# Expert rows combined beside the experts, slot by slot, and scattered to their tokens, instead of in a stage of their own

## The chip, the cores and the metric

The kernel runs on one core of a Trainium2 chip. A core has TensorE (matrix products, into PSUM), VectorE, ScalarE, GpSimd and SyncE, each with its own instruction order, and 16 DMA engines that all queues share. The metric is the device time of one execution in microseconds (us). In rows, PE is TensorE's matmuls, PEld its weight loads, DVE VectorE, ACT ScalarE, POOL GpSimd, SP SyncE; a q behind the name (SPq) is the engine's sequencer, which issues DMAs.

## The reference, cut to what matters

The program computes one layer of a hybrid backbone on 2176 tokens (2048 latent, 128 context; D = 1024) in float32. Its last part is a mixture of 16 experts, top 2, with a residual and a final norm. `hf` is the normed and modulated input of the experts, `x` the residual stream, `ga2` a modulation vector, one for latent and one for context tokens:

```python
expert_idx = ...                       # two experts per token
gate = take_along_axis(scores, expert_idx, axis=1); gate = gate / sum(gate)
# rows sorted by expert, each expert's rows padded to blocks of 128
x_rows = concatenate([hf, zeros])[src_token].reshape(n_blocks, 128, D)
y_rows = (silu(xb @ w1[e]) * (xb @ w3[e])) @ w2[e]      # for each block
y = sum(y_rows[dest_of_assign].reshape(n_tok, 2, D) * gate[..., None], axis=1)
x = x + ga2 * y
out = x * rsqrt(mean(x * x) + 1e-6) * final_g           # final RMSNorm
```

## The kernel before, in words

Tokens lie in NT = 17 tiles of 128 rows, tile 16 being the context (LAT = 16). `stage_tokens`, `stage_scan` and `stage_merge` compute everything up to the expert input; they leave `h2` (expert input) and `x2` (residual) in HBM scratch. Then:

`stage_route` works on [128, 17, 16] tables. VectorE's chain of small operations finds both experts of each token, the row `dest` that each assignment has in the sorted order, both gates, and the block table `src` (which token stands in each row of each of NB = 49 blocks; empty rows point at token 0). The last operation on VectorE, the CAST to `src` (L2954), waits for 34 small matmuls.

`stage_experts` runs 49 blocks of 128 rows. GpSimd gathers a block's rows of `h2` by an indirect DMA into one of four buffers X (L3029), when the block three earlier has been transposed. TensorE transposes X (`rows`), multiplies by w1 and w3 of the block's expert (16 matmul records of up to 512 columns), transposes the activated block (`activated`) and multiplies by w2 (`down`). These are skewed: in step b stand up(b), activated(b-1), rows(b+1), down(b-1). ScalarE does the sigmoid, half of the transposed copy and half of the result's copy `yo`, and issues the store of the block to scratch `yr`; VectorE does the other halves, the two products and the copy aT. SP loads the weights of expert e when expert e-4's last block has ended, and, between the loads, the 17 tiles of `x2` into SBUF (L3021).

`stage_combine` follows when the experts have ended. For each of 17 token tiles GpSimd gathers the two result rows of every token out of `yr` by `dest` (L3219, two buffers), ScalarE scales the first by its gate (L3232), VectorE adds the second scaled (L3286), multiplies by ga2 (L3289) and adds x2 (L3291), ScalarE squares with a sum (L3246) and takes the root (L3236), VectorE the reciprocal (L3270) and the final product (L3273), and SP stores the tile.

The order on each engine is written out by hand; nothing schedules it. Engines wait on semaphores: `after(e, sem, t)` waits until operation t has been counted, `freed` until a buffer's t-th use has ended, `wait_ge` for a number. An engine waits in order: what stands behind a wait waits too.

Of the kernel before, what the change touches and what calls it, by code (L numbers as in the profile page):

```python
# [19 lines left out]
P = 128  # L20
# [2763 lines left out]
def stage_route(nc, io, scr, K):  # L2784


    with ExitStack() as ctx:
# [25 lines left out]
        in_pos = K["x2"][:, 0:5, :].rearrange("p a n -> p (a n)")[:, 0:2 * NT * P].rearrange("p (a n) -> p a n", n=P)  # L2813
        in_blk = K["x2"][:, 5:7, :].rearrange("p a n -> p (a n)")[:, 0:2 * NT * NB].rearrange("p (a n) -> p a n", n=NB)
# [6 lines left out]
        sig_ok, step_ok, cnt_ps, ones_ok = (sem("r_" + n) for n in ("sig_ok", "step_ok", "cnt_ps", "ones_ok"))  # L2821
# [10 lines left out]
        with nc.Block() as block:  # L2832
# [4 lines left out]

            @block.gpsimd
            def _(pool):
                nc.gpsimd.memset(ones[:, :], 1.0).then_inc(ones_ok, 1)  # L2840

# [19 lines left out]
            def _(dve):  # L2861
# [62 lines left out]
                then(v.tensor_tensor(in_blk, wide(blk[:, :], NB), over(iotab, 2 * NT), ALU.is_equal))  # L2924
# [13 lines left out]
                then(v.tensor_tensor(K["gate"][:, :, :], g12[:, :, :], over(grec[:, :], 2), ALU.mult))  # L2938
# [19 lines left out]
def stage_experts(nc, io, scr, K):  # L2958

    with ExitStack() as ctx:  # L2960
        def sb(name, shape):
# [5 lines left out]
        S = 4  # L2967
# [7 lines left out]
        yo = [sb(f"e_yo{i}", [P, D]) for i in range(2)]  # L2975
# [3 lines left out]
        x2_in = sem("e_x2_in")  # L2979
        xT_ps, xT_ok, up_ps, sg_ok, sl_ok, a_ok, aT_ps, aT_ok, y_ps, y_ok = (sem("e_" + n) for n in (  # L2980
            "xT_ps", "xT_ok", "up_ps", "sg_ok", "sl_ok", "a_ok", "aT_ps", "aT_ok", "y_ps", "y_ok"))
        TB, UB, AB, YB = (0, 1), (2, 3), 4, (5, 6)

        def blocks(e, step):

            for i in range(S):
                step(i, i, 0, False)
            with e.Fori(1, NB // S) as j:
                for i in range(S):
                    step(j * S + i, i, j, False)  # L2990
            step(NB - 1, 0, NB // S, True)

        with nc.Block() as block:
            @block.sync
            def _(sp):

                for e in range(NEXP + 1):
# [16 lines left out]

                    if e == WSLOTS:
                        sp.dma_start(K["fg"][:, :], io["final_g"].partition_broadcast(P)).then_inc(x2_in, 16)
                    elif e > WSLOTS:
                        for t in range(2 * (e - WSLOTS - 1), min(2 * (e - WSLOTS), NT)):  # L3020
                            sp.dma_start(K["x2"][:, t, :], scr["x2"][t]).then_inc(x2_in, 16)  # L3021
                sp.wait_ge(x2_in, 16 * (NT + 1))

            @block.gpsimd
            def _(pool):
                for b in range(NB):
                    if b >= S:
                        pool.wait_ge(xT_ps, b - S + 1)
                    pool.indirect_dma_start(X[b % S][:, :], None, scr["h2"].rearrange("t p n -> (t p) n"),  # L3029
                                            bass.IndirectOffsetOnAxis(K["src"][:, b:b + 1], 0)).then_inc(x_in[b % S], 16)  # L3030

            @block.scalar
            def _(act):
# [9 lines left out]
                def finish(b, i, n):  # L3043

                    after(act, y_ps, b + 1)
                    freed(act, y_st[i % 2], n * 2 + i // 2, 16)
                    a(yo[i % 2][:, 0:512], ps[:, YB[0], :], ACT.Copy).then_inc(y_ok, 1)
                    after(act, y_ok, b, 2)
                    act.dma_start(scr["yr"][bass.ds(b, 1)].rearrange("a p n -> (a p) n"), yo[i % 2][:, :])\
                        .then_inc(y_st[i % 2], 16)  # L3050

                def step(b, i, n, last):
# [5 lines left out]
                    if not (isinstance(b, int) and b == 0):  # L3058
                        finish(b - 1, i - 1, n)

                blocks(act, step)
                finish(NB - 1, 0, NB // S)
# [4 lines left out]
            def _(dve):  # L3067
# [14 lines left out]
                def finish(b, i, n):  # L3082

                    after(dve, y_ps, b + 1)
                    freed(dve, y_st[i % 2], n * 2 + i // 2, 16)
                    v.tensor_copy(yo[i % 2][:, 512:1024], ps[:, YB[1], :]).then_inc(y_ok, 1)

                def step(b, i, n, last):
# [11 lines left out]
                    if not first:  # L3100
                        finish(b - 1, i - 1, n)

                blocks(dve, step)
                activated(NB - 1)
                finish(NB - 1, 0, NB // S)

            @block.tensor
            def _(pe):
# [3 lines left out]
                def rows(b, i, n):  # L3112
                    after(pe, x_in[i], n, 16)
                    freed(pe, xT_ok, b, 2)
                    for k in range(KD):
                        ins = nc.tensor.transpose(ps[:, TB[k // 4], (k % 4) * P:(k % 4 + 1) * P],  # L3116
                                                  X[i][:, k * P:(k + 1) * P], ident)
# [24 lines left out]
                def step(b, i, n, last):  # L3142
# [14 lines left out]
                    if not last:  # L3157
                        rows(b + 1, (i + 1) % S, n if i < S - 1 else n + 1)
# [3 lines left out]
                blocks(pe, step)  # L3162
                activated(NB - 1)
                down(NB - 1, slot_of(NB - 1))


def stage_combine(nc, io, scr, K):

    with ExitStack() as ctx:
        def sb(name, shape):  # L3170
            return ctx.enter_context(nc.sbuf_tensor(name, shape, F32))

        sem = Sems(nc, ctx)
        home = iter(K["big"][:, i * D:(i + 1) * D] for i in range(24))
        r = [[next(home) for i in range(2)] for k in range(2)]
        x, fg = K["x2"], K["fg"]
        ga2 = K["big"][:, 22 * D:24 * D].rearrange("p (v n) -> p v n", v=2)
        p_in = sem("f_p_in")
        g1 = [sb(f"f_g{i}", [P, 2]) for i in range(2)]
        acc, x3 = ([next(home) for i in range(2)] for n in ("acc", "x3"))  # L3180
        acc2, acc3, sq = (next(home) for n in range(3))
        yo = [next(home) for i in range(2)]
        ss, ms, sd, rs = (sb("f_" + n, [P, 1]) for n in ("ss", "ms", "sd", "rs"))
        r_in, y_st = ([sem(f"f_{n}{i}") for i in range(2)] for n in ("r_in", "y_st"))
        g_ok, a_ok, b_ok, c_ok, x3_ok, ss_ok, ms_ok, sd_ok, rs_ok, y_ok = (sem("f_" + n) for n in (
            "g_ok", "a_ok", "b_ok", "c_ok", "x3_ok", "ss_ok", "ms_ok", "sd_ok", "rs_ok", "y_ok"))

        def tile_of(ap, t):
            return ap[bass.ds(t, 1)].rearrange("a p n -> (a p) n")

        def tile_rows(sbuf, t):
            return sbuf[:, bass.ds(t, 1), :].rearrange("p a n -> p (a n)")

        with nc.Block() as block:  # L3194
            @block.sync
            def _(sp):

                for i in range(2):
                    sp.nop().then_inc(y_st[i], 16)
                for v in range(2):  # L3200
                    late = scr["late"].rearrange("(v i k) p -> v i (k p)", v=2, i=4)
                    sp.dma_start(ga2[:, v, :], late[v, 3].partition_broadcast(P)).then_inc(p_in, 16)

                def step(t, b, n, left):
                    after(sp, y_ok, t)
                    sp.dma_start(tile_of(io["y_all"], t), yo[b][:, :]).then_inc(y_st[b], 16)

                over_tiles(sp, step)
                sp.wait_ge(y_st[0], 16 * 10)
                sp.wait_ge(y_st[1], 16 * 9)  # L3210

            @block.gpsimd
            def _(pool):
                rows = scr["yr"].rearrange("b p n -> (b p) n")
                for t in range(NT):
                    if t >= 2:
# [174 lines left out]
```

## Time and profile before

| | |
|---|---|
| time, median of 3 runs | 3852.94 us (3838.25 to 3876.73) |
| profiled execution, its own time | 3849.5 us |
| its span | 3847.7 us, mean granted clock of TensorE 0.945 |
| busy in the span | PE 3487.6 us (91%), DVE 1695.9 (44%), ACT 856.9 (22%), POOL 1285.2 (33%) |
| DMA | 574.80 MB, mean 149 GB/s |

How to read it: the profile is of one execution; its rows are compared with its own span. The span's last tenth holds the experts (to 3711 us) and the combine stage; the page's busy line for PE reads 9 in the slices of the experts and 0 in the last. "Idle before, releaser" in a row is the time that the engine stood still just before the instruction, and what ended that.

### The profile page before, as it was taken

How to read it: one execution, taken by the hardware profiler on the slowest of the kernel's cores; microseconds unless marked ns; L12 is line 12 of the kernel's file. 1: busy time of each engine (PE TensorE's matmuls, PEld its weight loads, DVE VectorE, ACT ScalarE, POOL GpSimd, SP SyncE). 2: the span in 40 equal slices, each digit the busy share in tenths (PEclk: the TensorE clock that was granted, in tenths of full speed). 3: DMA queues.
4: the chain of work that ended last, by engine and by line, in shares of the span. 5: the costliest groups of instructions: out<-in, count | busy, mean ns of one | idle time of the engine just before them, and what ended most of it. 6: DMA issues, size and time to landing. Idle time of an engine off the chain costs nothing. (4 is left out here: it accounts for less than half of the span.)

```text
span 3847.7 us, 57294 instructions
## 1 busy us (share of the span) xinstructions
PE 3487.6 (91%) x20775; PEld 2727.9 (71%) x20776; DVE 1695.9 (44%) x3597; ACT 856.9 (22%) x1712; POOL 1285.2 (33%) x1852
## 2 busy tenths in 40 slices
PE   8999999997699999999889999999999859999950
PEld 4766666774598999999878888888888734444420
DVE  2444444453544545554455554454543332222237
ACT  1222221222233333333121122121111101111113
POOL 0333333333345565655133234333332300000013
PEclk9999999998789999998899999999999969999985
DMA  8322333323233333333455574554644725764236
GB/s 294 110 93 82 104 109 109 109 99 116 83 105 83 85 100 104 102 105 78 135 205 193 204 280 164 203 205 156 217 162 164 266 82 213 261 225 158 93 117 205
DMA packets 319587, 574.80 MB, mean 149 GB/s; under 512 B 124446, under 2 KB 220828, under 8 KB 309660
## 3 DMA queue, kind: packets, MB, share of 16 engines
q1 hardware_dynamic: 270652, 465.95, 35.7%
q10 hardware_dynamic: 36784, 62.53, 4.4%
q0 software_dynamic: 11952, 43.52, 3.5%
q8 instruction: 142, 2.33, 0.2%
q14 instruction: 57, 0.47, 0.0%
HBM read 402.29 MB, written 169.64 MB: 149 GB/s over the span
## 5 line engine op out<-in xcount | busy, mean ns | idle before, releaser
L2547 PE MATMUL c_ps<-front 128*128 128x256 f32 (+1 forms) x3200 | 653.0, 365 | 20.3 <-ACT c_s L1856 5.4
L2547 PEld LDWEIGHTS c_ps<-front 128*128 128x128 f32 x3200 | 571.9, 192 | 94.5 <-issue 8.5
L739 PE MATMUL a_ps<-front,a_hT 128*128 128x512 f32 (+1 forms) x1088 | 416.1, 540 | 3.5 <-DVE a_mix L641 3.5
L3110 PE MATMUL e_ps<-front,e_xT 128*128 x784 | 347.7, 597 | 2.3 <-DVE e_xT L3072 2.3
L733 PE MATMUL a_ps<-a_hT,front 128*128 128x128 f32 x2992 | 344.8, 277 | 2.3 <-ACT a_hT L404 2.3
L733 PEld LDWEIGHTS a_ps<-a_hT,front 128*128 128x128 f32 x2992 | 341.5, 194 | 6.2 <-issue 2.9
L739 PEld LDWEIGHTS a_ps<-front,a_hT 128*128 128x128 f32 x1088 | 204.0, 190 | 199.5 <-issue 187.0
L3110 PEld LDWEIGHTS e_ps<-front,e_xT 128*128 128x128 f32 x784 | 149.5, 191 | 191.8 <-issue 191.7
L963 POOL TENSOR_TENSOR b_tmp<-b_tt,b_ta 128x126 f32<-128x126 f32 (+22 forms) x496 | 192.4, 388 | 245.5 <-DMA b_ta<-s_a 207.9
L1357 PE MATMUL b_ps<-front 64*128 64x128 f32 (+3 forms) x1972 | 199.3, 290 | 33.8 <-PEq L147 19.7
L2547 PE MATMUL c_ps<-front,c_ms 128*128 128x256 f32 x896 | 202.8, 388 | 22.7 <-ACT c_s L1856 18.1
L3029 POOL DMA_INDIRECT e_x<-s_h,src x49 | 46.2, 943 | 511.8 <-PE e_ps L3116 465.4
L966 POOL TENSOR_TENSOR b_tt<-b_tt,b_tmp 128x126 f32<-128x126 f32 (+22 forms) x496 | 200.7, 405 | 38.9
L2547 PEld LDWEIGHTS c_ps<-front,c_ms 128*128 128x128 f32 x896 | 173.8, 195 | 49.8 <-ACT c_s L1856 19.3
L2547 PE MATMUL c_ps<-c_ys,front 128*128 128x256 f32 x896 | 203.4, 383 | 4.5 <-DVE c_ys L2233 3.4
L1357 PEld LDWEIGHTS b_ps<-front 64*128 64x128 f32 (+1 forms) x1972 | 171.5, 193 | 47.5 <-issue 43.6
L2547 PEld LDWEIGHTS c_ps<-c_ys,front 128*128 128x128 f32 x896 | 169.2, 192 | 31.5 <-DVE c_ys L2233 3.8
L3110 PE MATMUL e_ps<-front,e_aT 128*128 x392 | 177.8, 596 | 1.6 <-DVE e_aT L3080 1.6
L675 POOL TENSOR_TENSOR a_shared<-a_shared,a_prm 128x512 f32<-128x512 f32 x17 | 37.9, 2228 | 355.8 <-ACT a_shared L437 355.8
L3080 DVE COPY e_aT<-e_ps 128x256 f32<-128x256 f32 x49 | 20.8, 425 | 304.8 <-PE e_ps L3127 304.8
L1357 PE MATMUL b_ps<-b_shd,front 128*128 128x128 f32 x544 | 129.2, 322 | 28.0 <-issue 28.0
L2414 DVE TENSOR_TENSOR c_u<-c_s,c_ps 128x256 f32<-128x256 f32 x112 | 46.9, 419 | 239.8 <-PE c_ps L2547 214.8
(377 smaller groups left out, 5548.2 us busy)
## 6 DMA issues: line engine op xcount, KB each, us to landing
front<-s_ws SPq DMA_DIRECT2D x48, 1792.0 KB, 7.5
front<-in_exp_w SPq DMA_DIRECT2D x48, 1024.0 KB, 10.1
s_ws<-front SPq DMA_DIRECT2D x16, 1792.0 KB, 9.8
s_D<-a_shared SPq DMA_DIRECT2D x34, 768.0 KB, 6.0
front<-s_D SPq DMA_DIRECT2D x34, 768.0 KB, 7.3
s_yr<-e_yo ACTq DMA_DIRECT2D x49, 512.0 KB, 2.9
front<-s_wt SPq DMA_DIRECT2D x6, 3584.0 KB, 11.7
front<-s_A SPq DMA_DIRECT2D x34, 512.0 KB, 5.9
```

The source lines that it names most:

```text
L675: g.tensor_tensor(kk0[:, :], Ks[:, :], prm[:, kkb, :], ALU.mult).then_inc(s["kk0_ok"], 1)
L733: ins = nc.tensor.matmul(ps[:, bank, j * P:(j + 1) * P], win[:, k, c:c + P], hT[b][:, k, :], start=k == 0, stop=k == KD - 1)
L739: ins = nc.tensor.matmul(ps[:, bank, 0:width], hT[b][:, k, :], win[:, k, c:c + width], start=k == 0, stop=k == KD - 1)
L963: g_.tensor_tensor(part, TT[:, i0:HR, k:k + 1].broadcast_to([P, m, k]), TA[:, k:k + 1, 0:k].broadcast_to([P, m, k]), ALU.mult).then_inc(tm ...
L966: g_.tensor_tensor(TT[:, i0:HR, 0:k], TT[:, i0:HR, 0:k], part, ALU.add).then_inc(ts_ok, 1)
L1357: return nc.tensor.matmul(out, lhsT, rhs, start=start, stop=stop)
L2414: v.tensor_tensor(u2[:, :], s1[b][:, :], ps[:, 1, 0:HALF], ALU.add).then_inc(s["u2_ok"], 1)
L2547: return nc.tensor.matmul(out, lhsT, rhs, start=start, stop=stop)
L3029: pool.indirect_dma_start(X[b % S][:, :], None, scr["h2"].rearrange("t p n -> (t p) n"), bass.IndirectOffsetOnAxis(K["src"][:, b:b + 1], 0 ...
L3080: v.tensor_copy(aT[:, :, :].rearrange("p k n -> p (k n)"), ps[:, AB, 0:2 * P]).then_inc(aT_ok, 1)
L3110: return nc.tensor.matmul(out, lhsT, rhs, start=start, stop=stop)
```

## The change

`stage_combine` is gone. Each block's rows are combined inside `stage_experts`, in units that the code calls ticks: tick c treats block c. Since a token's two rows lie in two blocks, the one in the later block does the work: it gathers the other row of its token from `yr` (blocks before it only), adds both with their gates, applies ga2 and the residual, norms, and is scattered to its token's row of the output. A row whose partner stands later, or an empty one, goes through the same arithmetic, and its result goes to a spare tile behind the output (`y_all` has NT + 1 tiles, the last left out of the result).

What each row needs (own gate, other gate, the other row's place, the output's place, whether it is a context token) is a record of 8 floats. `stage_route` fills a table of them by token, writes a table of defaults by slot to scratch `meta`, and GpSimd scatters the 2 x 17 x 128 records over it by `dest` at the start of the experts; ScalarE's queue loads it back as `slot` in step 4.

Tick c stands behind step c + 6 on ScalarE, VectorE and GpSimd (LAG = 6). From step 6 to step 39 one tick follows each step (R = 8 buffers for `yo`), from step 40 (TAIL) on 1.5 per step, and four, the last two partial, follow the last block. GpSimd's part of a tick: scatter the result c-2, gather the other rows of c+1, gather x2 of c+1, multiply the context part by the difference of the two ga2 vectors, add x2 (`base`). TensorE's instructions stay as they are. The loads of x2 on SP go; the two ga2 vectors and final_g are loaded behind expert 3.

```diff
 # stage_route, GpSimd and SP
+                sp.wait_ge(slot_ok, 2)
+                sp.dma_start(scr["meta"].rearrange("(b p) n -> p b n", p=P), K["slot"][:, :, :]).then_inc(K["meta_in"], 16)
...
+                nc.gpsimd.memset(K["slot"][:, :, :], 0.0).then_inc(slot_ok, 1)
...
 # stage_route, VectorE, ahead of the block table
-                then(v.tensor_tensor(K["gate"][:, :, :], g12[:, :, :], over(grec[:, :], 2), ALU.mult))
+                dve.wait_ge(zero_ok, 2)
+                then(v.tensor_scalar(mx[:, :], tok, 1.0, None, ALU.add))
+                then(v.tensor_scalar(K["vacant"][:, :], tok[:, 0:1], float(NT * P + 1), None, ALU.add))
+                for k in range(2):
+                    own, pair = K["meta"][:, k, :, :], dst[:, 1 - k, :]
+                    then(v.tensor_tensor(own[:, :, 0], g12[:, k, :], grec[:, :], ALU.mult))
...
 # stage_experts
-        S = 4
+        S, R, LAG, TAIL = 4, 8, 6, 40
...
+        def combined(b):
+
+            if not isinstance(b, int):
+                return [b - LAG]
+            if b < TAIL:
+                return [b - LAG] if b >= LAG else []
+            first = TAIL - LAG + (3 * (b - TAIL)) // 2
+            return list(range(first, TAIL - LAG + (3 * (b + 1 - TAIL)) // 2))
...
 # SP
-                        for t in range(2 * (e - WSLOTS - 1), min(2 * (e - WSLOTS), NT)):
-                            sp.dma_start(K["x2"][:, t, :], scr["x2"][t]).then_inc(x2_in, 16)
...
 # GpSimd
+                def gather(c):
...
+                    if c >= 4:
+                        pool.wait_ge(out_st, 16 * (c - 3))
+                    ready = max(c, 1)
+                    for before in range(max(ready - 2, 0), ready):
+                        stored(pool, before, before % R, before // R)
+                    rows = scr["yr"][0:ready].rearrange("b p n -> (b p) n")
+                    pool.indirect_dma_start(other[c % 4][:, :], None, rows, bass.IndirectOffsetOnAxis(K["other"][:, c:c + 1], 0))\
+                        .then_inc(r_in[c % 2], 16)
+                    if c >= 2:
+                        pool.wait_ge(x3_ok, c - 1)
+                    pool.indirect_dma_start(x2[c % 2][:, :], None, bases, bass.IndirectOffsetOnAxis(K["src"][:, c:c + 1], 0))\
+                        .then_inc(x2_in[c % 2], 16)
+
+                def tick(c):
+                    if 2 <= c:
+                        pool.wait_ge(out_ok, c - 1)
+                        if c >= 3:
+                            pool.wait_ge(out_st, 16 * (c - 2))
+                        pool.indirect_dma_start(results, bass.IndirectOffsetOnAxis(K["out"][:, c - 2:c - 1], 0),
+                                                other[(c - 2) % 4][:, :], None).then_inc(out_st, 16)
+                    if c + 1 < NB:
+                        gather(c + 1)
+                    if c < NB:
+                        pool.wait_ge(prompt_ok, c + 1)
...
+                        g_.tensor_tensor(prompt[:, :], prompt[:, :], ga[:, 1, :], ALU.mult).then_inc(dga_ok, 1)
+                        pool.wait_ge(dga_ok, c + 1)
+                        pool.wait_ge(x2_in[c % 2], 16 * (c // 2 + 1))
+                        g_.tensor_tensor(x2[c % 2][:, :], x2[c % 2][:, :], prompt[:, :], ALU.add).then_inc(base_ok, 1)
...
+                for a in range(2 * NT):
+                    k, t = a % 2, a // 2
...
+                    pool.indirect_dma_start(slots, bass.IndirectOffsetOnAxis(K["dest"][:, k, t:t + 1], 0),
+                                            K["meta"][:, k, t, :], None).then_inc(meta_st, 16)
...
 # ScalarE
+                    if isinstance(b, int) and b == 4:
+                        act.wait_ge(meta_st, 16 * 2 * NT)
+                        act.dma_start(K["slot"][:, :, :], scr["meta"].rearrange("(b p) n -> p b n", p=P)).then_inc(meta_in, 16)
...
+                    a(yo[i][:, :], yo[i][:, :], ACT.Copy, scale=row[i % 2][:, 0:1]).then_inc(own_ok, 1)
...
+                        a(junk[:, :], other[(i - 1) % 4][:, :], ACT.Square, accum_out=st[(i - 1) % 2][:, 0:1]).then_inc(ss_ok, 1)
+                    if not static or c < NB:
+                        after(act, sum_ok, c)
+                        freed(act, base_ok, c)
+                        a(prompt[:, :], other[i % 4][:, :], ACT.Copy, scale=row[i % 2][:, 4:5]).then_inc(prompt_ok, 1)
+                    if not static or 1 <= c <= NB:
+                        after(act, ms_ok, c - 1)
+                        a(st[(i - 1) % 2][:, 2:3], st[(i - 1) % 2][:, 1:2], ACT.Sqrt).then_inc(sd_ok, 1)
...
 # VectorE
+                def tick(c, i, n):
+                    static = isinstance(c, int)
+                    k = (i - 1) % 4
+                    if not static or 1 <= c <= NB:
+                        after(dve, base_ok, c - 1)
+                        after(dve, ga0_ok, c - 1)
+                        v.tensor_tensor(other[k][:, :], yo[(i - 1) % R][:, :], x2[(i - 1) % 2][:, :], ALU.add).then_inc(x3_ok, 1)
+                    if not static or c >= 2:
+                        after(dve, sd_ok, c - 2)
+                        v.reciprocal(st[i % 2][:, 3:4], st[i % 2][:, 2:3]).then_inc(rs_ok, 1)
+                        after(dve, rs_ok, c - 2)
+                        after(dve, x3_ok, c - 2)
+                        own = other[(i - 2) % 4]
+                        v.scalar_tensor_tensor(own[:, :], own[:, :], st[i % 2][:, 3:4], K["fg"][:, :], ALU.mult, ALU.mult)\
+                            .then_inc(out_ok, 1)
+                    if not static or c < NB:
+                        own = other[i % 4]
+                        after(dve, own_ok, c)
+                        dve.wait_ge(r_in[i % 2], (n * (R // 2) + i // 2) * 16 + 16)
+                        v.scalar_tensor_tensor(own[:, :], own[:, :], row[i % 2][:, 1:2], yo[i][:, :], ALU.mult, ALU.add)\
+                            .then_inc(sum_ok, 1)
+                        after(dve, sum_ok, c)
+                        v.tensor_tensor(yo[i][:, :], own[:, :], ga[:, 0, :], ALU.mult).then_inc(ga0_ok, 1)
...
-def stage_combine(nc, io, scr, K):
```

The first place is GpSimd from the end of routing to the third full tick: the order before (49 gathers of the experts and 34 of the combine stage) and the order now. `e_x<-s_h` is the gather of x rows, `e_x<-s_x` that of x2, `e_other` the other rows, `y_all` the scatter of results.

```order
L3029 DMA e_x<-s_h,src 128x1024 x49
...
L3219 DMA front<-s_yr,dest 128x1024 x34
```

```order
L3139 DMA s_meta<-meta,dest 6272x8 x14
L3094 DMA e_x<-s_h,src 128x1024 x4
L3106 DMA e_other<-s_yr,other 128x1024
L3110 DMA e_x<-s_x,src 128x1024
...
L3094 DMA e_x<-s_h,src 128x1024
L3118 DMA y_all<-e_other,out 2304x1024
L3106 DMA e_other<-s_yr,other 128x1024
L3110 DMA e_x<-s_x,src 128x1024
L3126 TENSOR_TENSOR e_prompt<-e_prompt,e_ga 128x1024
L3129 TENSOR_TENSOR e_x<-e_x,e_prompt 128x1024
```

A block's gather of x rows stood alone; now three more indirect DMAs and two tensor operations follow it, and the scatter stands ahead of the two gathers and these ahead of the tensor operations.

The second place is VectorE in one pass of the looped part, before and now.

```order
L3080 COPY e_aT<-e_ps 128x256
L3094 TENSOR_TENSOR e_sl<-e_sg,e_ps 128x256
L3097 TENSOR_TENSOR e_av<-e_sl,e_ps 128x256
L3072 COPY e_xT<-e_ps 128x512
L3086 COPY e_yo<-e_ps 128x512
```

```order
L3237 COPY e_yo<-e_ps 128x512
...
L3280 TENSOR_TENSOR e_other<-e_yo,e_x 128x1024
...
L3283 RECIPROCAL e_st<-e_st 128x1
L3287 SCALAR_TENSOR_TENSOR e_other<-e_other,e_st,front 128x1024
...
L3293 SCALAR_TENSOR_TENSOR e_other<-e_other,e_row,e_yo 128x1024
L3296 TENSOR_TENSOR e_yo<-e_other,e_ga 128x1024
L3299 TENSOR_SCALAR e_st<-e_st 128x1
...
L3242 COPY e_row<-slot 128x8
L3229 COPY e_aT<-e_ps 128x256
```

Seven operations of a tick, four of them on 1024 columns, stand between a block's yo copy and the next block's aT copy, for which TensorE waits.

The third place is ScalarE in the same pass, now (before, no table was loaded in the expert stage).

```order
L3190 ACTIVATE e_yo<-e_yo,e_row 128x1024
...
L3199 ACTIVATE e_junk,e_st<-e_other 128x1024
L3203 ACTIVATE e_prompt<-e_other,e_row 128x1024
L3206 ACT_TABLE_LOAD
L3206 ACTIVATE e_st<-e_st 128x1
L3178 ACT_TABLE_LOAD
L3178 ACTIVATE e_sg<-e_ps 128x256
```

A pass now changes the function table twice, once for the root and once for the next sigmoid.

## Rows read from the trace of the kernel before

**Rows 1.** The page's head: span and instructions.

```profile
span 3847.7 us, 57294 instructions
```

**Rows 2.** Busy us by engine (xcount) in two stretches, then PEclk, DMA share, GB/s.

```profile
3400.00:3500.00 100.00, 100.00 (x301) 49.25 (x300) 21.48 (x44) 13.61 (x26) 8.45 (x9) 1.00 0.57 200
...
3711.50:3844.50 133.00, 0.00 (x0) 0.00 (x0) 89.04 (x120) 41.91 (x70) 46.38 (x34) 0.51 0.61 209
```

**Rows 3.** Timeline of the expert stage: start us, us, engine, line, out<-in [idle before].

```profile
3406.34 0.94 POOL L3029 DMA_INDIRECT e_x<-s_h,src  x1 [10.46 <-PE e_ps L3116]
...
3409.54 0.69 DVE L3086 COPY e_yo<-e_ps 128x512 f32<-128x512 f32 x1 [2.51 <-PE e_ps L3110]
...
3417.74 0.94 POOL L3029 DMA_INDIRECT e_x<-s_h,src  x1 [10.46 <-PE e_ps L3116]
```

**Rows 4.** Groups by line and shape, combine stage: xcount | busy, mean ns | idle.

```profile
L3273 DVE SCALAR_TENSOR_TENSOR front<-front,f_rs 128x1024 f32<-128x1024 f32 x17 | 21.8, 1284 | 1.9
...
L3289 DVE TENSOR_TENSOR front<-front 128x1024 f32<-128x1024 f32 x17 | 20.8, 1225 | 0.6
...
L3232 ACT ACTIVATE front<-front,f_g 128x1024 f32<-128x1024 f32 x17 | 19.5, 1148 | 68.8 <-DMA front<-s_yr,dest 68.1 <-DVE f_g L3261 0.7
L3246 ACT ACTIVATE front<-front 128x1024 f32<-128x1024 f32 x17 | 17.8, 1049 | 19.1 <-DVE front L3291 19.1
```

**Rows 5.** Timeline of the combine stage, one period on VectorE and GpSimd.

```profile
3739.00 1.27 DVE L3286 SCALAR_TENSOR_TENSOR front<-front,f_g 128x1024 f32<-128x1024 f32 x1
...
3740.55 1.80 POOL L3219 DMA_INDIRECT front<-s_yr,dest  x1 [4.69 <-DVE front L3286]
...
3741.69 1.23 DVE L3291 TENSOR_TENSOR front<-front,x_all 128x1024 f32<-128x1024 f32 x1
3742.66 1.07 POOL L3219 DMA_INDIRECT front<-s_yr,dest  x1 [0.30 <-issue]
3742.83 0.16 DVE L3270 RECIPROCAL f_rs<-f_sd 128x1 f32<-128x1 f32 x1
...
3743.13 1.28 DVE L3273 SCALAR_TENSOR_TENSOR front<-front,f_rs 128x1024 f32<-128x1024 f32 x1
```

**Rows 6.** GpSimd's 128x1024 operation (ns min/median/max); then VectorE beside one.

```profile
L2148 POOL TENSOR_TENSOR c_h<-c_h,c_rowp x15: 2346/2362/3315, 2258.5 to 3065.5; 128x1024 f32<-128x1024 f32 x15
...
3067.14 2.75 DVE L2339 SCALAR_TENSOR_TENSOR c_ob<-front,c_stat,c_ys 128x1024 f32<-128x1024 f32 x1
```

**Rows 7.** Timeline of ScalarE where its function table changes.

```profile
2261.39 1.28 ACT L1875 ACT_TABLE_LOAD   x1
2262.68 0.42 ACT L1875 ACTIVATE front<-c_t 128x256 f32<-128x256 f32 x1
```

**Rows 8.** DMA queues 3200:3700 (packets, MB, share); then line 3029's landings.

```profile
q0 software_dynamic: 5760, 20.97, 12.7%
...
DMA to landing us min/median/max: 4.0/4.4/10.1
```

**Rows 9.** Timeline from routing into the experts: VectorE, GpSimd, TensorE.

```profile
3132.72 0.21 DVE L2954 CAST src<-r_ps 128x49 uint32<-128x49 f32 x1 [5.00 <-PE r_ps L2856]
...
3138.55 0.94 POOL L3029 DMA_INDIRECT e_x<-s_h,src  x1 [0.30 <-issue]
...
3157.95 2.41 PE L3110 MATMUL e_ps<-front,e_xT 128*128 x5 [1.27 <-DVE e_xT L3072]
```

**Rows 10.** Timeline at the end of the experts and at the program's end.

```profile
3711.45 0.69 DVE L3086 COPY e_yo<-e_ps 128x512 f32<-128x512 f32 x1 [3.89 <-PE e_ps L3110]
...
3842.42 1.28 DVE L3273 SCALAR_TENSOR_TENSOR front<-front,f_rs 128x1024 f32<-128x1024 f32 x1
```

**Rows 11.** A gap of TensorE; then stretches as in rows 2, PEclk third from last.

```profile
2217.77 6.46 PE L2547 MATMUL c_ps<-front,c_ms 128*128 128x256 f32 x16 [7.37 <-ACT c_s L1856]
...
2213.00:2223.00 10.00, 5.23 (x12) 4.21 (x13) 4.00 (x9) 2.39 (x4) 2.58 (x4) 0.51 0.98 370
3158.00:3200.00 42.00, 42.00 (x127) 20.75 (x128) 7.86 (x17) 5.12 (x10) 2.82 (x3) 1.00 0.50 175
```

More of the change, by code:

```diff
@@ L2974, in stage_experts @@
         aT = sb("e_aT", [P, 2, P])
-        yo = [sb(f"e_yo{i}", [P, D]) for i in range(2)]
+        yo = [sb(f"e_yo{i}", [P, D]) for i in range(R)]
+        other = [sb(f"e_other{i}", [P, D]) for i in range(4)]
+        x2 = [sb(f"e_x2{i}", [P, D]) for i in range(2)]
+        prompt, junk = sb("e_prompt", [P, D]), sb("e_junk", [P, D])
+        ga = sb("e_ga", [P, 2, D])
+        row = [sb(f"e_row{i}", [P, 8]) for i in range(2)]
+        st = [sb(f"e_st{i}", [P, 4]) for i in range(2)]
         w_in, x_in = [sem(f"e_w_in{i}") for i in range(WSLOTS)], [sem(f"e_x_in{i}") for i in range(S)]
@@ L2982, in stage_experts @@
+        row_ok, own_ok, sum_ok, prompt_ok, ga0_ok, dga_ok, base_ok, x3_ok, ss_ok, ms_ok, sd_ok, rs_ok, out_ok = (
+            sem("e_" + n) for n in ("row_ok", "own_ok", "sum_ok", "prompt_ok", "ga0_ok", "dga_ok", "base_ok", "x3_ok",
+                                    "ss_ok", "ms_ok", "sd_ok", "rs_ok", "out_ok"))
         TB, UB, AB, YB = (0, 1), (2, 3), 4, (5, 6)
[L2984 to L2991, printed above, removed]
+        def combined(b):
[5 more added lines that the diff above has]
+            return list(range(first, TAIL - LAG + (3 * (b + 1 - TAIL)) // 2))
@@ new lines, in after_blocks, with blocks, one @@
+        def after_blocks():
+            return range(combined(NB - 1)[-1] + 1, NB + 2)
+        def blocks(e, step, tick):
+            def one(b, i, n, last):
+                step(b, i, n, last)
+                for c in combined(b):
+                    if isinstance(c, int):
+                        tick(c, c % R, c // R)
+                    else:
+                        tick(c, (i - LAG) % R, n + (i - LAG) // R)
+            for i in range(R):
+                one(i, i, 0, False)
+            with e.Fori(1, TAIL // R) as j:
+                for i in range(R):
+                    one(j * R + i, i, j, False)
+            for b in range(TAIL, NB):
+                one(b, b % R, b // R, b == NB - 1)
@@ L2997, in _ @@
             def _(sp):
+                late = scr["late"].rearrange("(v i k) p -> v i (k p)", v=2, i=4)
                 for e in range(NEXP + 1):
@@ L3032, in _ @@
+                for b in range(S + 2, LAG + S):
+                    gather_x(b)
+                gather(0)
+                for b in range(LAG, NB):
+                    if b + S < NB:
+                        gather_x(b + S)
+                    for c in combined(b):
+                        tick(c)
+                for c in after_blocks():
+                    tick(c)
+                pool.wait_ge(out_st, 16 * NB)
             @block.scalar
@@ L3104, in _ @@
+                blocks(dve, step, tick)
                 activated(NB - 1)
-                finish(NB - 1, 0, NB // S)
+                finish(NB - 1, 0, NB // R)
+                for c in after_blocks():
+                    tick(c, c % R, c // R)
             @block.tensor
```

250 lines of the change are left out of this document (112 added, 138 removed).

## The prediction, as it stood before the result

> **What bounds the kernel now.** I read the page first, then stretches by engine, then order in time. The span is 3847.7 us [rows 1]; the profiled execution took 3849.5 us, 1.8 us around the span, and stands 3.4 us under the median of 3852.94 (runs 3838.25 to 3876.73, so about 1% is what a measurement of this kernel can tell from no change). Two stretches matter. In the expert stage TensorE is busy 100.00 of 100 us, VectorE 21.48, ScalarE 13.61, GpSimd 8.45 [rows 2]: TensorE alone sets the pace. One block lasts 11.4 us; the gathers of x rows stand at 3406.34 and 3417.74, one per block [rows 3]. From 3711.5 to 3844.5, the combine stage, TensorE does nothing and no engine is full (VectorE 89.04 of 133 us) [rows 2]: this is a chain of gather, scale, add and norm, 17 times at 7.8 us. The change wants to put it beside the 11.4 us blocks, so the question is whether a tick (one block's combine) fits into 11.4 us.
>
> **What goes.** The combine stage ends the program now: the last yo copy of the experts starts at 3711.45, the last normalising operation at 3842.42 [rows 10]. All of it goes, 131 us of path, and so do 17 loads of x2 on SP, which hide behind the blocks.
>
> **What comes, ahead of the ticks.** In routing VectorE gets 16 small operations and loses one: 15 by some 0.22 us = 3.3 us. They stand ahead of the CAST to src, where VectorE idles 5.00 us for TensorE [rows 9]: nothing on the path. GpSimd fills two small tables there, hidden behind VectorE. In the expert stage GpSimd first issues 34 scatters of 32-byte records, behind the first four gathers. By a gather's 0.94 and a 0.30 gap [rows 5, 9] that is 42 us from 3140, so until 3182; ScalarE waits for them at the end of step 4, about 3200: hidden. If each cost 1.80 + 0.30 [rows 5] they would end at 3211 and cost up to 12 us once; I take 0. Reading the table back (ScalarE's queue) has about 12 us until VectorE wants it at the end of step 5; I take 0.
>
> **What comes in each of 49 ticks.** VectorE: add (x3), reciprocal, normalise (out), scaled sum, multiply by ga, two or three small ones: 2 x 1.28 + 2 x 1.23 + 0.6 = 5.6 us [rows 4]; with the 2.5 us that it has per block now, 8.1 of 11.4. ScalarE: three passes over 1024 columns, 1.15 + 1.15 + 1.05 [rows 4], and two table loads of 1.28 [rows 7], since Sigmoid and Sqrt now alternate: about 6.3, with its 1.6 of now 7.9. GpSimd: three more indirect DMAs and two 128x1024 tensor operations of 2.36 each [rows 6]. Neither VectorE nor ScalarE is full. GpSimd is the one that decides, because its work stands in one loop:
>
> base(c-1) from GpSimd releases VectorE's x3(c-1), then out(c-2), which releases GpSimd's scatter, behind which in GpSimd's order stand the gathers of other and x2 for c+1, and behind them the multiply and add that make base(c). VectorE's next x3 waits for that. Time from the start of one x3 to the next:
> - x3 start to out start: 3741.69 to 3743.13 in the same sequence of the combine stage, 1.44 us. Out start to GpSimd's start: 3739.00 to 3740.55, 1.55 us [rows 5]. Sum 2.99.
> - scatter, gather, gather. An issue alone takes 0.94 [rows 3]; under a VectorE operation on two SBUF operands 1.80, and one that only begins under it 1.07, with gaps of 0.30 [rows 5]. Sum and ga-multiply run on VectorE from 2.64 to 5.2, so: 1.80 + 0.30 + 1.07 + 0.30 + 0.94 = 4.41. Sum 7.40. The prompt product that GpSimd needs is there: the scaled sum ends at 3.9, ScalarE's copy takes 1.15, so 5.1.
> - two tensor operations, 4.72, and three hand-overs of about 0.1 (estimate). Sum 12.4 us.
>
> The fourth indirect DMA of a block (x rows) falls into the 2.99 us in which GpSimd waits for out, and costs nothing. **So a tick takes 12.4 us against TensorE's 11.4**: GpSimd becomes the pace-maker by 1.0 us, and TensorE, whose x gathers are issued well ahead, waits instead for VectorE's copies, which now stand behind a tick. The bounds: without any slowing of issues 3 x 0.94 gives 11.4; with all three at 1.80, 14.0. I take 12.4 because the row's pattern (first issue covered, second barely) is the one that the order of work gives here.
>
> **The clock.** One gap of about 1 us in each block leaves the clock up: block 1 started after 1.27 us of idling and the stretch from 3158 ran at 1.00 [rows 9, 11]. A gap of 7.37 us went with a granted clock of 0.51 in the slice [rows 11]. In the last nine blocks 13 ticks must go by (1.5 per block), four blocks hold two, and TensorE idles some 12 us in each of them. Half clock for up to 10 us costs TensorE up to 5 us each time; most is covered by GpSimd's loop, I take 6 in all, bounds 0 and 20.
>
> **DMA.** The share is 0.57 in the expert stage [rows 2]. A tick adds 3 x 128 packets of 4 KB; 5760 software packets took 12.7% of 16 engines over 500 us [rows 8], so 0.176 us each and 4.2 us of all engines per tick: 0.57 x 11.4/12.4 + 4.2/12.4 = 0.86. The gather of other is issued 5.1 us into a loop and may land 12 us later before it delays anything; such gathers landed after 4.4 us, 10.1 at worst [rows 8]. I take 0, bound below.
>
> **The sum.** Tick 0 begins with block 7. x3(0) can start after the yo copy, which takes 0.69 at a block's start [rows 3]: block 1 began at 3157.95 [rows 9], so 3157.95 + 7 x 11.4 + 0.7 = 3238.5. x3(1) still goes at TensorE's pace, 3249.9. Then 47 loops of 12.4 = 582.8: x3(48) at 3832.7. Behind it add 1.23, square 1.25, mean, root, reciprocal and hand-overs 0.8, normalise 1.28, hand-over 0.28, scatter to landing 5: 9.8, so 3842.5. With 6 for the clock 3848.5, with 1.8 around it 3850.3 against 3849.5: 131 us of stage are exchanged for 49 us of slower blocks, a start six blocks late (68 us) and a drain. On the median 3.4 more: **3854 us, no change**.
>
> **A rule beside it.** The rows show that VectorE and GpSimd hinder each other: a scalar_tensor_tensor of 1.28 took 2.75 beside a GpSimd tensor operation [rows 4, 6], an issue 1.80 for 0.94 [rows 3, 5]. The Trainium skill's page "SBUF — State Buffer" (Door sections on the shared port pair) has it as an exclusive lock for a whole instruction, between GpSimd and a VectorE operation with two SBUF inputs, not as a slowing. By that rule the whole first issue would be pushed behind both operations, as in the third rival; the trace agrees with the direction, and its 1.80 is less than the full wait would be.
>
> **Rivals.**
> 1. *The issues are not slowed* (or hand-overs are shorter), the tick fits in 11.4 us and TensorE stays the bound. For: the operation under which 1.80 was seen is a tensor_tensor, while half of the cover here is a scalar_tensor_tensor. x3(48) = 3238.5 + 48 x 11.4 = 3785.7; + 9.8 + 6 + 1.8 + 3.4 = 3807, 1.2% faster; 3801 without the clock's 6. Chance 0.22.
> 2. *DMA landings.* With the share at 0.86, each of the 12 late expert loads (3 MB) pushes a gather past its 12 us. At 4 us each, 48 us: 3902. For: landing already varies from 4.4 to 10.1 [rows 8]. Against: the slack. Chance 0.13.
> 3. *GpSimd is locked out* (the other side, slower): its three issues stand still while VectorE does sum and multiply, until 5.2 us, and then take 3 x 0.94 + 0.60 = 3.4. Loop 8.6 + 5.0 = 13.6, 47 x 1.2 = 56 us more: 3910; with all issues at 1.80, 14.0 and 3929. It decides from a loop of 13.2 us on (38 us more, +1%). Chance 0.15.
> 4. *ScalarE's two table switches cost twice the 1.28 of the row*, 2.6 each. Then Sigmoid comes 2.7 us later, VectorE's copies with it, and x3 starts 0.9 us behind GpSimd's base: loop 13.3, 3898. Against: the load at 2261.39 was followed by its function 1.29 us later [rows 7]. The Trainium skill, "ScalarE: Activation LUTs" (What ACT_TABLE_LOAD costs), counts a drain of about 1.38 us on top of the load. Chance 0.05.
> 5. *It does not do what it says at the start*: the record table comes late and shifts the ticks by 12 us or more. That stays within the forecast's range.
>
> **Numbers.** Forecast with loops of 11.9 to 12.9 us (3830 to 3878): 0.45. With rivals 1 to 4 as above, faster by over 1% (under 3814) 0.20, slower by over 1% (over 3891) 0.28, within it 0.52. The range takes in rival 1 down to 3800 and rival 3 up to 3925.
>
> **What would show it.** After: no stage behind the experts, the last TensorE matmul about 50 us ahead of the end; the distance of two e_other adds on VectorE 12.4 us in the middle of the expert stage; GpSimd's first issue of a tick at 1.8 us, third at 0.94; TensorE's wait named as VectorE's e_aT or e_xT; two ACT_TABLE_LOADs per block. A distance of 11.4 is rival 1; VectorE waiting for the DMA into e_other, rival 2; issues over 1.8 or a stretched multiply, rival 3; VectorE's e_sl waiting for ScalarE long, rival 4. The forecast fails if the order of GpSimd's and VectorE's work in a loop is not the one that I drew, since then tensor operations of both overlap.

## The result, and the profile after

The changed kernel took 3840.53 us in the median of 20 runs (3815.91 to 3857.26), the kernel before 3855.35 us in 20 (3831.34 to 3879.92): a ratio of 0.9956, 95% interval 0.9937 to 0.9976. It is faster by 0.44%, clear of noise. The forecast was 3854 us and "no change".

The page after: span, then the 40 slices of TensorE, GpSimd and the granted clock.

```profile
span 3840.3 us, 58173 instructions
...
PE   8999999997699999999889999999999859999963
...
POOL 0333333333355555555232244343332234888875
PEclk9999999998799989999899999999999959999986
```

The stretch of idle TensorE at the end has shrunk from 136 us (its last matmul ended at 3711.4 of 3847.7 us) to 42 (3798.5 of 3840.3). GpSimd now stands at 7 to 8 tenths in most of the experts' slices, and TensorE's granted clock is down in the last two slices, in which TensorE still works. The profiled execution took 3842.1 us. The first gather of the experts stands anywhere between 3128 and 3162 us in the profiles of this study, so I count from there: 3847.7 - 3134.6 = 713.1 us before, 3840.3 - 3137.4 = 702.9 us after, 10.2 us less. (Experts and combine stage together were thus the last 18.5% of the span before, and not its last tenth.) The medians differ by 14.8 us, with an interval from 9 to 24, so the profiles and the medians agree; the stages ahead, which hold the rest, are the same code but for the small operations in routing.

Busy us per engine in a stretch of whole ticks (PE, PEld, DVE, ACT, POOL, then PEclk, DMA share, GB/s), to be held against the first line of [rows 2], which is of 100 us:

```profile
3300.00:3500.00 200.00, 193.91 (x569) 92.16 (x568) 127.61 (x200) 127.54 (x165) 171.00 (x100) 1.00 0.87 316
```

TensorE 97% instead of 100%, VectorE 64% instead of 21%, GpSimd 86% instead of 8%. One loop on VectorE and GpSimd, in the timeline, from one x3 add (the operation that writes e_other from e_yo and e_x) to the next:

```profile
3457.64 1.22 DVE L3280 TENSOR_TENSOR e_other<-e_yo,e_x 128x1024 f32<-128x1024 f32 x1 [1.69 <-POOL e_x L3129]
...
3457.75 1.97 POOL L3094 DMA_INDIRECT e_x<-s_h,src  x1
...
3458.97 1.29 DVE L3287 SCALAR_TENSOR_TENSOR e_other<-e_other,e_st,front 128x1024 f32<-128x1024 f32 x1
...
3460.17 1.28 DVE L3293 SCALAR_TENSOR_TENSOR e_other<-e_other,e_row,e_yo 128x1024 f32<-128x1024 f32 x1
...
3460.53 1.79 POOL L3118 DMA_INDIRECT y_all<-e_other,out  x1 [0.82 <-DVE e_other L3287]
...
3461.48 1.22 DVE L3296 TENSOR_TENSOR e_yo<-e_other,e_ga 128x1024 f32<-128x1024 f32 x1
...
3462.63 0.96 POOL L3106 DMA_INDIRECT e_other<-s_yr,other  x1 [0.30 <-issue]
...
3463.89 0.94 POOL L3110 DMA_INDIRECT e_x<-s_x,src  x1 [0.30 <-issue]
...
3464.85 2.37 POOL L3126 TENSOR_TENSOR e_prompt<-e_prompt,e_ga 128x1024 f32<-128x1024 f32 x1
...
3467.30 2.35 POOL L3129 TENSOR_TENSOR e_x<-e_x,e_prompt 128x1024 f32<-128x1024 f32 x1
...
3469.69 1.23 DVE L3280 TENSOR_TENSOR e_other<-e_yo,e_x 128x1024 f32<-128x1024 f32 x1 [1.73 <-POOL e_x L3129]
```

The distance of the two adds is 12.05 us; I had drawn 12.4. The order of work is the drawn one: add, reciprocal, normalise; GpSimd's scatter starts 1.56 us after the start of normalise (1.55 in [rows 5]); its issue takes 1.79 us beside VectorE's scaled sum and multiply, the second issue 0.96, the third 0.94; then two tensor operations; then at once the next add. GpSimd idles 0.8 us per tick, ahead of the scatter.

The end, last add, last normalise, last scatter, then a stretch of all engines:

```profile
3821.06 1.22 DVE L3280 TENSOR_TENSOR e_other<-e_yo,e_x 128x1024 f32<-128x1024 f32 x1 [4.73 <-POOL e_x L3129]
...
3824.21 1.28 DVE L3287 SCALAR_TENSOR_TENSOR e_other<-e_other,e_st,front 128x1024 f32<-128x1024 f32 x1
3828.09 0.95 POOL L3118 DMA_INDIRECT y_all<-e_other,out  x1 [3.11 <-DMA y_all<-e_other,out]
...
3828.50:3840.30 11.80, 0.00 (x0) 0.00 (x0) 0.00 (x0) 0.00 (x0) 0.55 (x1) 0.50 0.11 44
```

The last scatter is issued at 3828.09, after 3.1 us of idling, as it waits for the one before it to land; it has landed at 3831.4. Then the program lasts 8.9 us more with hardly anything busy. The trace's record of that time is a DRAIN of GpSimd (the instruction that closes its part of a stage), from 3831.59 on, begun behind its wait for the scatter, of 7329 ns. In the kernel before, GpSimd's DRAINs behind its last x gather (6599 ns) and behind its last gather of the combine stage (10702 ns) lay beside other work; they ended 5.4 and 8.7 us after the end of that last issue.

### The profile page after: what moved, and what is told of

It reads as the page before. It is cut to its first block and busy times, and to the rows that moved or that the text cites. A ratio compares the mean times of both kernels' runs of the same rounds, so it can differ in the third digit from the quotient of the medians.

```text
span 3840.3 us, 58173 instructions
## 1 busy us (share of the span) xinstructions
PE 3513.4 (91%) x20775; PEld 2734.3 (71%) x20776; DVE 1864.2 (49%) x3841; ACT 1096.0 (29%) x1971; POOL 1718.9 (45%) x2101
## 5 line engine op out<-in xcount | busy, mean ns | idle before, releaser
L3313 PE MATMUL e_ps<-front,e_aT 128*128 x392 | 190.1, 630 | 53.2 <-DVE e_aT L3229 53.2
L2547 PEld LDWEIGHTS c_ps<-front,c_ms 128*128 128x128 f32 x896 | 175.4, 197 | 49.9 <-ACT c_s L1856 18.6
L3313 PEld LDWEIGHTS e_ps<-front,e_aT 128*128 128x128 f32 x392 | 75.1, 202 | 132.6 <-issue 132.2
L2107 POOL TENSOR_TENSOR c_ms<-c_c,front 128x256 f32<-128x256 f32 x16 | 11.7, 729 | 316.0 <-DVE c_c L2460 316.0
## 6 DMA issues: line engine op xcount, KB each, us to landing
front<-s_wt SPq DMA_DIRECT2D x6, 3584.0 KB, 11.4
```

Source lines behind the costliest of these rows:

```text
L2547: return nc.tensor.matmul(out, lhsT, rhs, start=start, stop=stop)
L3313: return nc.tensor.matmul(out, lhsT, rhs, start=start, stop=stop)
```

## The experiments

Each kernel is the changed one with the edit shown. Two rivals to my account were kept: that VectorE paces, held up by ScalarE's table loads (the waits below show e_sl waiting for e_sg 42 us in 200), and that the DMA paces (share 0.87). All readings are of one profile per kernel, in us; distance is the median of the x3 adds' distances in the middle of the stage, and the last two columns count from the first gather. end_wait differs from the changed kernel only behind the last scatter, and its last add still comes 1.4 us earlier: a difference of that size in one of the last two columns says nothing.

| kernel | first gather | last add | distance | last add, counted | end, counted |
|---|---|---|---|---|---|
| before | 3134.6 | | | | 713.1 |
| changed | 3137.4 | 3821.1 | 12.05 | 683.6 | 702.9 |
| no_product | 3140.8 | 3785.3 | 11.5 | 644.5 | 663.7 |
| extra_op | 3159.1 | 3861.3 | 12.48 | 702.2 | 721.5 |
| same_table | 3153.4 | 3835.7 | 12.04 | 682.3 | 701.5 |
| tail48 | 3134.8 | 3815.8 | 12.05 | 681.0 | 700.2 |
| lag5 | 3143.9 | 3816.1 | 12.05 | 672.2 | 691.5 |
| end_wait | 3128.5 | 3810.7 | 12.04 | 682.2 | 698.9 |
| product_on_vector | 3161.5 | 3813.0 | 11.5 | 651.5 | 671.1 |
| all_three | 3148.8 | 3792.6 | 11.5 | 643.8 | 661.0 |
| all_four | 3133.2 | 3766.2 | 11.5 | 632.9 | 650.1 |

**Less work for GpSimd.**

```diff
-g_.tensor_tensor(prompt[:, :], prompt[:, :], ga[:, 1, :], ALU.mult).then_inc(dga_ok, 1)
+g_.tensor_tensor(prompt[:, 0:8], prompt[:, 0:8], ga[:, 1, 0:8], ALU.mult).then_inc(dga_ok, 1)
```

> Leaves out part of the computation: GpSimd's product for context tokens runs on 8 columns instead of 1024, the rest of a tick is as it was. Theory A (GpSimd's loop of 12.05 us per tick paces the experts): the loop loses 2.36 - 0.2 = 2.1 us, falls under TensorE's 11.4, so the distance of two x3 adds in the middle of the stage becomes 11.4, and in the last nine blocks about 10 us where a block holds two ticks; 33 x 0.65 + 15 x 1.5 = about 45 us off the end. Theory B (VectorE paces, because its copies wait for ScalarE's sigmoid behind two table loads): distance stays 12.05, end within 5 us. Theory C (the DMA share of 0.92 paces): distance stays at about 12, and VectorE begins to wait for the DMA into e_other.

The end came 39 us earlier, and the distance fell to 11.2 and 11.6 in turn, 11.4 on average: TensorE's pace. GpSimd's timeline shows where the slack went: it now waits 3.6 us for VectorE ahead of the scatter (0.8 before), and the gather of x rows takes 0.97 in place of 1.97, because no VectorE operation on two SBUF operands is under way when it begins.

```profile
3476.16 1.78 POOL L3118 DMA_INDIRECT y_all<-e_other,out  x1 [3.63 <-DVE e_other L3287]
...
3480.48 0.21 POOL L3126 TENSOR_TENSOR e_prompt<-e_prompt,e_ga 128x8 f32<-128x8 f32 x1
3480.76 2.35 POOL L3129 TENSOR_TENSOR e_x<-e_x,e_prompt 128x1024 f32<-128x1024 f32 x1
3483.26 0.97 POOL L3094 DMA_INDIRECT e_x<-s_h,src  x1
```

The theories of VectorE and of the DMA fall here: the DMA share even rose to 0.92 in the same 200 us.

The two sizes of issue are the same instruction, and what is added is a wait, not a slower pace. In the changed kernel 127 issues begin while VectorE works on 1024 columns of two SBUF operands; each ends 0.81 to 0.91 us after that one operation has ended, whether 0.06 or 1.15 us of it were left. The operation that VectorE starts next does not hold the issue: the scatter of 3460.53 ends at 3462.32, 0.87 behind the scaled sum and in the middle of the multiply. One scatter that began with 0.77 us of the multiply left took 1.63:

```profile
3557.91 1.23 DVE L3296 TENSOR_TENSOR e_yo<-e_other,e_ga 128x1024 f32<-128x1024 f32 x1
...
3558.37 1.63 POOL L3118 DMA_INDIRECT y_all<-e_other,out  x1 [2.23 <-issue]
```

At half pace during those 0.77 us it would have ended 0.3 us earlier (an estimate from the 0.94 of an issue alone). The kernel before agrees in all its 30 such issues, [rows 5] among them: the 1.07 is an issue with 0.26 us of the add left, and it ends 0.81 behind it.

**More work for GpSimd.**

```diff
+g_.tensor_tensor(pad[:, :], pad[:, :], pad[:, :], ALU.mult).then_inc(pad_ok, 1)   # [128, 256], between the product and the add
```

> GpSimd gets one more 128x256 tensor operation per tick (0.73 to 0.77 us), on a buffer of its own, ahead of the last add. Theory A: the distance of two x3 adds becomes 12.05 + 0.85 = 12.9 us and the end comes about 48 x 0.85 = 40 us later. Theory B or C: GpSimd has 0.8 us idle per tick (it waits for out), so the distance stays 12.05 and the end within 5 us.

The distance grew by 0.43 us, not 0.85, and the end came 18.6 us later, where 47 x 0.43 would be 20.2. The timeline explains the half: the operation took 0.62 and began before the one ahead of it had quite ended, since what it waits for had long been there; the add behind it begins 2.87 us after the product in place of 2.45.

```profile
3481.92 2.36 POOL L3127 TENSOR_TENSOR e_prompt<-e_prompt,e_ga 128x1024 f32<-128x1024 f32 x1
3484.22 0.62 POOL L3129 TENSOR_TENSOR e_pad<-e_pad 128x256 f32<-128x256 f32 x1
3484.79 2.35 POOL L3132 TENSOR_TENSOR e_x<-e_x,e_prompt 128x1024 f32<-128x1024 f32 x1
```

So what is added to the loop appears at the end nearly in full (in the last blocks a few loops that TensorE had drawn out are drawn out less), and GpSimd's 0.8 us of idling gives nothing back, as they lie in a wait inside the loop. The size that I expected was wrong by half; that the loop pays for each added piece holds.

**Without the table switches.**

```diff
-a(st[...][:, 2:3], st[...][:, 1:2], ACT.Sqrt).then_inc(sd_ok, 1)
+a(st[...][:, 2:3], st[...][:, 1:2], ACT.Copy).then_inc(sd_ok, 1)
```

> Leaves out the root: ScalarE copies the mean square, so that no function table changes in the expert stage (two loads of 1.28 us per tick go). Theory A: distance 12.05, end within 5 us; VectorE's e_sl no longer waits 2.6 us for e_sg. Theory B: VectorE's copies come 2.6 us earlier, distance 11.4 to 11.6, end 25 us earlier or more.

Distance 12.04, end 1.4 us earlier, which is within what end_wait shows for no change at all. Who waited for whom on VectorE (total us, times, longest), 200 us of the changed kernel, then of this one:

```profile
DVE e_sl L3251 <- ACT e_sg L3178: 42.0, 16, 2.6
DVE e_other L3280 <- POOL e_x L3129: 28.7, 17, 1.7
```

```profile
DVE e_yo L3237 <- PE e_ps L3313: 40.1, 17, 2.5
DVE e_other L3280 <- POOL e_x L3129: 30.3, 17, 1.9
DVE e_sl L3251 <- ACT e_sg L3178: 1.0, 2, 0.5
```

The 42 us that VectorE waited for the sigmoid are gone, and VectorE waits for TensorE instead, as long; its wait for GpSimd stays at 30. A wait that is large in the list of waits was not on the path.

**No catching up.** `TAIL` 48 in place of 40.

> No catching up: one tick per block to the last block, eight ticks behind it (in place of three), the rest unchanged. Theory A (GpSimd's loop paces the last blocks as well): the last x3 add within 5 us of before, perhaps 3 us earlier, as TensorE's clock stays up to its last block; TensorE ends some 60 us earlier. Rival (the 1.5 ticks per block shorten the end): every tick moved behind the last block costs up to its 12 us, 4 to 5 ticks, 50 us later.

(Behind the last block of the changed kernel stand four ticks, the last two partial, so four are moved.) The last add came 2.7 us earlier, and TensorE ended 51 us earlier: the 1.5 ticks per block bought nothing, since GpSimd's loop has no room for more than one per 12 us. In the changed kernel TensorE idles 11.64 us in a block with two ticks (11.0 to 12.4 in the other three), and runs the products behind it near half clock, 0.54 in the stretch shown:

```profile
3669.48 6.39 PE L3313 MATMUL e_ps<-front,e_aT 128*128 x8 [11.64 <-DVE e_aT L3229]
...
3664.00:3676.00 12.00, 6.52 (x9) 2.84 (x10) 6.79 (x12) 4.75 (x8) 8.46 (x6) 0.54 0.37 131
```

**One block earlier.** `LAG` 5 in place of 6, the table read back in step 3.

> Ticks five blocks behind instead of six, the record table read back one step earlier; nothing else. Theory A (one loop of fixed length from the first tick to the end): the first x3 add comes one TensorE block, 11.4 us, earlier, the distance stays 12.05, and the end comes 11.4 us earlier, counted from GpSimd's first gather. Rival (the table is late, so the first tick waits for it, or the end hangs on TensorE's last block): less than 4 us.

11.4 us to the tenth, with the distance unchanged. The first add came 10.8 us earlier, and the rest came in small parts from the second and from the irregular loops, so the tenth is luck.

**Who waits for the last scatter.**

```diff
 # GpSimd                                   # SP
-pool.wait_ge(out_st, 16 * NB)             +sp.wait_ge(out_st, 16 * NB)
```

> SP instead of GpSimd waits for the landing of the last scatter. The last scatter landed at 3831 of 3840.3 us in the changed kernel, and GpSimd's closing DRAIN took 7.33 us behind its wait. If the DRAIN takes its 7.3 us from the last issue on, the end comes 2.4 us earlier (counted from the first gather); if it begins to count only when the transfer has landed, the end stays.

From last add to end 16.7 us in place of 19.3: 2.5 us gained. That is the whole time from the end of the last issue (3829.05 in the changed kernel) to the start of the DRAIN behind its wait (3831.59). The DRAIN's record is now longer, 8.5 us in place of 7.3, but it begins ahead of the last issue and ends 7.3 us after that issue's end. So the 7.3 us count from the issue, and the landing lies inside them; the first of the two expectations came true.

**The product on VectorE**, all of the computation kept:

```diff
 # GpSimd, ahead of the add
-g_.tensor_tensor(prompt[:, :], prompt[:, :], ga[:, 1, :], ALU.mult).then_inc(dga_ok, 1)
 # VectorE, behind the multiplication by ga
+after(dve, prompt_ok, c)
+v.tensor_tensor(prompt[:, :], prompt[:, :], ga[:, 1, :], ALU.mult).then_inc(dga_ok, 1)
```

> The whole computation, but VectorE instead of GpSimd forms the product for context tokens. Theory A: the loop falls to 12.05 - 2.4 = 9.7 us, under TensorE's 11.4, and VectorE's tick grows by 1.27 to 7.1 us, which with 2.6 for the block's own copies still fits 11.4: distance 11.4 on average, end 30 us earlier than the changed kernel, counted from the first gather (702.9 to 673). Rival (VectorE, now at about 9.8 of 11.4 us, holds TensorE up): distance 11.8 to 12.1, end within 10 us.

End at 671.1, 31.8 us earlier than the changed kernel (673 expected). TensorE is full again, VectorE at 77%, GpSimd at 60%:

```profile
3300.00:3500.00 200.00, 200.00 (x593) 97.69 (x592) 154.68 (x227) 132.68 (x175) 120.71 (x87) 1.00 0.93 339
```

It gives back 7.4 us of no_product's 39, 6.5 of them from tick 34 to the last add, where VectorE's longer tick stands ahead of TensorE's blocks: behind each pair of ticks the next loop took 13.3 to 14.1 us, against 11.8 to 12.7 in no_product.

**Together.** all_three is product_on_vector, lag5 and end_wait; all_four adds tail48 to it.

> Product on VectorE, ticks five blocks behind, SP waits for the last scatter. Theory A: the three add up less a part, since in a stage paced by TensorE the earlier start saves only a loop of 10 at the end: 673 - 10 - 2 = about 661 us from first gather to end, against 713 before and 703 in the changed kernel: 1.3% faster than before. Rival: within 0.5% of the changed kernel.

3817.32 us in the median of 6 runs, against 3863.56 of the kernel before on the same chip: ratio 0.9897 (95% interval 0.9858 to 0.9937), so faster by 1%, clear of noise. 661.0 from the first gather, as expected.

> The kernel of all_three without catching up (one tick per block to the last, the rest behind it). In all_three the blocks with two ticks hold TensorE up until its clock falls, and the next loop takes 13.3 to 13.8 us. Theory A: 43 loops at TensorE's 11.4 and five behind the last block at 9.6: last x3 add at 92.5 + 490 + 48 = 631 us from the first gather, in place of 643.8, so the end at about 648, 13 us earlier than all_three. Rival (the ticks left behind the last block cost more than the catching up did): the last add at 643 or later.

3799.08 us against 3865.61: ratio 0.9857 (0.9804 to 0.9910), and 650.1 us from the first gather (648 expected): 10.9 less than all_three, the last add at 632.9 where 631 was expected. Four loops behind the last block took 9.6 us each and the last 8.7; the one ahead of them took 12.8 in place of 11.4. The edit that gave 2.7 us while GpSimd paced gave 10.9 once TensorE did.

## Why the prediction was wrong

The path was right: one loop through GpSimd and VectorE paces the ticks, TensorE follows it with a wait of 0.4 us per block, and 131 us of stage are exchanged for slower blocks, a late start and a drain. Two terms of the sum were mis-sized, the length of the loop and the end, and with the first of them the verdict "no change" fell. Counted from the first gather, I had the end at 3848.5 - 3134.6 = 713.9 us; it came at 702.9. By the steps:

- **The loop's length, the step that failed**: 12.4 us forecast, 12.05 measured, 47 times: -16.4 us. Of the 0.35, add to normalise had 1.33 where I took 1.44 from the combine stage; the second issue 0.96 where I took 1.07; product, add and hand-overs 4.84 where I took 5.02, as hand-overs cost 0.02 to 0.08 each and not my estimate of 0.1. The 1.07 was misread: it is an issue with 0.26 us of an operation of VectorE left, and here 0.07 are left. Each part is small; 47 loops make 0.1 us into 5 us, and a change of 0.4% hung on them.
- **The first add** at 103.4 us, forecast 103.9; the second 11.72 behind it, forecast 11.4: -0.2 for both together.
- **Loops out of pattern**: six took 12.3 to 13.3 us, 4.4 us above pattern together, and the very last 9.87 as it has no gathers: +2. Four of the six lie in the last nine blocks, where VectorE waited 3.5 to 6.8 us for TensorE's products at the low clock, ahead of the copy of yo; they are 2.9 us above pattern together, which is what the clock cost, where I had set 6 aside. As that cost stands in the +2 already, the 6 are taken off whole: -6. tail48, with one such loop left, gained 2.7. In the longest, 13.3 us from 3554 on, the scatter began 1.4 us late with no wait that the profile shows; why stays open.
- **The drain**: 9.8 us forecast, 19.3 measured, +9.5. I had ended the program with the landing, and so put what follows it at nothing without a reason: 8.9 us, 7.3 of them GpSimd's closing DRAIN. The last scatter's wait for the one before it was missing as well, 2.3 us more between normalise and issue than I took, and the landing took 3.3 us from the issue where I took 5. The trace of before has a DRAIN of 10.7 us, but beside other work.
- Routing took 0.3 us more, and the record table cost nothing, as forecast: 34 scatters at 0.97 us ended at 3188, and ScalarE did not wait.
- TensorE held the clock in the blocks of one tick (1.00 from 3300 to 3500), as forecast; its wait was 0.4 us per block where I had 1.0.

-16.4 - 0.2 + 2 - 6 + 9.5 = -11.1, against the measured -11.0: the two largest errors had opposite signs. That the number came so near is therefore luck in part: with the end sized right, the forecast would have been some 20 us above the measured time.

Rivals: the unslowed issue (1) did not come, 1.79 and 1.97 us in the changed kernel against 0.94 to 0.98 where VectorE stood still. DMA landings (2) did not: the profile of the changed kernel names no wait of VectorE for a gather, at a share of 0.92 in the busiest 100 us (3300 to 3400), and those of lag5 and tail48 name one each, of 1.5 and 1.4 us, once in 49 ticks. GpSimd locked out by both operations (3) did not: its scatter's issue ended at 3462.32, VectorE's multiply at 3462.70. But half of that rival is in the rows: the issue is held until the operation under way has ended. I had quoted the Trainium skill's "SBUF — State Buffer" (SBUF: two separate sides) for an exclusive lock for a whole instruction, and worked out from it that the issue stands behind both operations. The trace agrees with the lock for the one operation under way (0.92 us of waiting and then 0.87), and not with a wait for the next. That is the prediction's 1.80, which it took for a slowing; as a number for the first issue it served, as the order of work is the same. ScalarE's table switches (4) cost 1.28 us each and no more: the load at 3450.61 was followed by its function at 3451.90, and the next load at 3452.12. (By its own terms that rival's time was 3854 + 47 x 0.9 = 3896 us and not 3898, and the 3929 of the third lies outside the stated range; neither bears on the outcome.)

```profile
3450.61 1.28 ACT L3206 ACT_TABLE_LOAD   x1
...
3451.90 0.20 ACT L3206 ACTIVATE e_st<-e_st 128x1 f32<-128x1 f32 x1
3452.12 1.28 ACT L3178 ACT_TABLE_LOAD   x1
...
3453.41 0.39 ACT L3178 ACTIVATE e_sg<-e_ps 128x256 f32<-128x256 f32 x1
...
3453.83 0.42 DVE L3251 TENSOR_TENSOR e_sl<-e_sg,e_ps 128x256 f32<-128x256 f32 x1 [2.64 <-ACT e_sg L3178]
```

The Trainium skill ("ScalarE: Activation LUTs", What ACT_TABLE_LOAD costs) counts a drain on top of each load; these rows show none, as the function starts 0.01 us after the load. And same_table shows that even both loads are off the path.

That the change is worth 0.44% and not more lies, then, in the 0.65 us by which GpSimd's loop is longer than a block (34 blocks and 15 ticks behind), in the sixth block of lag, and in the end. product_on_vector, lag5, tail48 and end_wait take these back one by one.

Open: why the stages ahead of the experts end up to 33 us apart between runs of kernels that share them; why a DRAIN of GpSimd ends 5.4 to 8.7 us after the last issue; and by what part of an issue it has to wait for VectorE's operation.

## What to carry to other kernels

Work moved beside a full engine costs what its longest loop through several engines takes, not what the busiest engine adds up to: GpSimd had 0.8 us to spare per tick and paced all the same. Write the loop down from start to start, and take every hand-over from a row, since an error of 0.1 us counts once per loop. Price an issue beside VectorE by what is left of the operation under way, plus 0.87 us, and not by a factor. Write down what stands behind the last landing too. When a loop is a little longer than the block it rides on, move one operation of it to an engine that waits anyway; only then does the order of the tail matter.

## What the hardware showed that I had not expected

GpSimd's DRAIN at the end of the changed kernel takes 7.3 us. It counts from the end of the last issue when GpSimd does not wait for the landing itself (end_wait), so this kernel ends 8.9 us after its data have landed when GpSimd waits, and 6.4 when SP does. An issue of an indirect DMA of 128 rows mostly takes 0.94 to 0.98 us alone. When it begins under a VectorE operation on two SBUF operands, tensor_tensor or scalar_tensor_tensor, it ends 0.81 to 0.91 us after that operation, which made up to 2.02 us here; the operation behind neither holds it nor grows (1.28 and 1.22 us as before). GpSimd's tensor operations stayed at 2.36 us beside VectorE's copies out of PSUM.
